# LayerNorm sums of the gMLP gate values: eight ones products on TensorE become one product of a block sum made by VectorE

**Profile.** One profiled execution on the slowest core, in us unless ns is written; L12 is line 12 of the kernel. 1 busy time (PEld: TensorE's weight loads), 2 busy tenths in 40 slices (PEclk: granted clock), 3 DMA queues, 4 the chain that ended last, 5 costly groups with the idle time before them and its releaser, 6 DMA issues.

```text
span 1393.8 us, 18198 instructions
## 1 busy us (share of the span) xinstructions
PE 1342.9 (96%) x7707; PEld 860.1 (62%) x7707; DVE 370.7 (27%) x825; ACT 178.1 (13%) x376; POOL 62.0 (4%) x87
## 2 busy tenths in 40 slices
PE   6999998999999999989999999999999999999986
PEld 5888887888888888758755534434343443444432
DVE  3535885321111016933300010201111011011112
ACT  1231324010001001042100000000000100100002
POOL 2003310000000102000000000000000000000000
PEclk9999999999999999999999999999999999999998
DMA  8536722564546333410999999999999999999994
GB/s 265 205 124 237 263 91 91 182 202 128 176 149 211 99 121 121 128 43 16 352 402 402 402 397 398 392 402 394 405 399 393 403 392 404 387 377 404 390 404 196
DMA packets 169666, 381.48 MB, mean 274 GB/s; under 512 B 7660, under 2 KB 63516, under 8 KB 169530
## 3 DMA queue, kind: packets, MB, share of 16 engines
q1 hardware_dynamic: 161571, 358.96, 69.5%
q0 software_dynamic: 3184, 11.40, 2.7%
q10 hardware_dynamic: 4834, 9.99, 2.2%
HBM read 372.41 MB, written 9.01 MB: 274 GB/s over the span
## 4 chain that ended last, share of the span: by engine, by line
PE 88%; DVE 6%; DMA 3%; SPq 1%; issue 1%; ACT 1%; ACTq 0%; DVEq 0%
PE ps L1711 30%; PE ps L2176 16%; PE ps L2241 13%; PE ps L2191 8%; PE ps L2201 4%; DVE region L1415 3%; PE ps L1937 3%; PE ps L2252 2%; DMA big<-in_moe_w_down_dram 1%; PE ps L2133 1%; PE ps L2095 1%; PE ps L2144 1%; PE ps L2218 1%; DMA big<-in_w_in_even_dram 1%; PE ps L1720 1%
## 5 line engine op out<-in xcount | busy, mean ns | idle before, releaser
L1711 PE MATMUL ps<-big 128*128 128x264 f32 x1376 | 314.9, 391 | 3.4 <-DMA big<-in_w_in_even_dram 3.4
L1711 PEld LDWEIGHTS ps<-big 128*128 128x128 f32 x1376 | 264.3, 193 | 50.2 <-DMA big<-in_w_in_even_dram 3.5
L2176 PE MATMUL ps<-big,region 128*64 128x384 f32 (+3 forms) x1200 | 217.7, 459 | 6.5 <-DMA big<-in_moe_w_gate_dram 3.5
L2176 PEld LDWEIGHTS ps<-big,region 128*64 128x64 f32 (+1 forms) x1200 | 115.5, 147 | 104.3 <-issue 62.1
L1711 PE MATMUL ps<-region,big 128*128 128x264 f32 x704 | 160.0, 390 | 3.7 <-ACT region L965 3.7
L2241 PE MATMUL ps<-big,region 128*64 128x512 f32 (+1 forms) x608 | 157.6, 609 | 2.2 <-DMA big<-in_moe_w_down_dram 1.6
L1711 PEld LDWEIGHTS ps<-region,big 128*128 128x128 f32 x704 | 134.4, 192 | 27.3 <-issue 4.1
L2191 PE MATMUL ps<-big,region 128*64 128x384 f32 (+1 forms) x720 | 111.0, 460 | 0.0
L2241 PEld LDWEIGHTS ps<-big,region 128*64 128x64 f32 (+1 forms) x608 | 50.5, 146 | 95.0 <-issue 91.3
L2191 PEld LDWEIGHTS ps<-big,region 128*64 128x64 f32 x720 | 51.3, 137 | 56.6 <-issue 49.0
L1626 DVE TENSOR_TENSOR region<-region,ps 128x384 f32<-128x384 f32 (+1 forms) x24 | 12.1, 520 | 225.5 <-PE ps L2176 225.5
(11 more groups left out here) (371 smaller groups left out, 1032.0 us busy)
## 6 DMA issues: line engine op xcount, KB each, us to landing
big<-in_moe_w_up_dram SPq DMA_DIRECT2D x48, 1536.0 KB
big<-in_moe_w_gate_dram SPq DMA_DIRECT2D x40, 1536.0 KB
big<-in_moe_w_down_dram SPq DMA_DIRECT2D x40, 1536.0 KB
big<-in_w_in_even_dram SPq DMA_DIRECT2D x10, 2048.0 KB
big<-in_moe_w_gate_dram SPq DMA_DIRECT2D x16, 1024.0 KB
big<-in_moe_w_up_dram SPq DMA_DIRECT2D x16, 1024.0 KB
big<-in_moe_w_down_dram SPq DMA_DIRECT2D x16, 1024.0 KB
region<-in_moe_w_gate_dram SPq DMA_DIRECT2D x8, 1536.0 KB
```

The costliest lines, as they stand in the source:

```text
L1711: ins = mm(ps[:, 0:T], w[:, c, cols:cols + P], src[:, c, :], start=c == 0, stop=c == nk - 1)
L2176: ins = mm(out, xg[:, 4 * j + c, 0:cap], w[:, c, r, :], start=j + c == 0, stop=j + c == 4)
```

**Old kernel.**

- median of 3 runs: 1396.18 us (1393.98 to 1398.44)
- the profiled execution, its own time: 1395.54 us
- its span: 1393.8 us
- TensorE matmuls, busy: 1342.9 us (96%)
- VectorE, busy: 370.7 us (27%)
- ScalarE, busy: 178.1 us (13%)
- GpSimd, busy: 62.0 us (4%)
- granted TensorE clock, mean: 0.986 of full speed

**Task.**

```python
def layernorm(x, g, b):
    mu = jnp.mean(xf, axis=-1, keepdims=True)
    var = jnp.mean(jnp.square(xf - mu), axis=-1, keepdims=True)
    y = (xf - mu) * lax.rsqrt(var + LN_EPS) * g + b
def chunk_gmlp(u, v, ln_g, ln_b, w_s, b_s):
    u = jax.nn.gelu(u)
    v = layernorm(jax.nn.gelu(v), ln_g, ln_b)
    ...
    mixed = jnp.einsum('gij,bcjgd->bcigd', ws, vp) + b_s
    return u * mixed, v
def even_mixer(...):
    z, xbc, dt_raw, u, v = jnp.split(h @ w_in, [s1, s2, s3, s4], axis=-1)
    ...   # short conv, SSD heads, gated norm on (z, xbc, dt)
    g_out, v_rows = chunk_gmlp(u, v, ...)
    mix = jnp.concatenate([y, g_out], axis=-1) @ w_out
```

**Patch.** For the mean, VectorE adds the eight gelu'd blocks into `rstd` after sample 2 (seven adds, each waiting for the one before), and TensorE multiplies that sum by the ones once. For the variance, VectorE adds the eight squared blocks into block 0 of SQ1, after the centring, and TensorE again makes one product. The seven-and-seven adds stand in VectorE's list, and `stat_one` waits for them at the places in TensorE's list where the eight products stood. The counts that `stat_two` waits for in later norms move by two.

```diff
             for k in range(5):
                 sample_in(k)
                 sample_out(k)
+                if k == 2:
+                    dve.wait_ge(sem("gv_ready"), 2)
+                    then(v.tensor_tensor(rstd[:, :], GV[:, 0, :], GV[:, 1, :], ALU.add))
+                    for c in range(2, DC):
+                        dve.wait_ge(sem("gv_ready"), c + 1)
+                        ins = v.tensor_tensor(rstd[:, :], rstd[:, :], GV[:, c, :], ALU.add)
+                        if c < DC - 1:
+                            then(ins)
+                        else:
+                            ins.then_inc(sem("sq_summed"), 1)
                 if k == 3:
                     layer_norm_mean("lnv_mean", GV, "gv_cent")
+                    for c in range(1, DC):
+                        dve.wait_ge(sem("vsq_ready"), c + 1)
+                        ins = v.tensor_tensor(SQ1[:, 0, :], SQ1[:, 0, :], SQ1[:, c, :], ALU.add)
+                        if c < DC - 1:
+                            then(ins)
+                        else:
+                            ins.then_inc(sem("sq_summed"), 1)
...
+            def stat_one(name, at, total):
+                pe.wait_ge(sem("stat_read"), STATS.index(name))
+                pe.wait_ge(sem("sq_summed"), at)
+                mm(STAT[:, 0:T], ones[:, :], total, start=True, stop=True).then_inc(sem("stat_full"), 1)
...
-                pe.wait_ge(sem("sq_summed"), k)
+                pe.wait_ge(sem("sq_summed"), 2 + k)
...
                     if s == 0 and j == 1:
-                        for c in range(DC):
-                            stat("lnv_mean", "gv_ready", 0, GV, c)
+                        stat_one("lnv_mean", 1, rstd[:, :])
                     if s == 1 and j == 0:
-                        for c in range(DC):
-                            stat("lnv_var", "vsq_ready", 0, SQ1, c)
+                        stat_one("lnv_var", 2, SQ1[:, 0, :])
```

**Estimate beforehand.** TensorE was taken to set the time where the change acts, with VectorE full there too. About 3 us of TensorE's delay stay, plus a quarter of a 2 us stall: 3.5 us more, 1399.7 us, range 1397.2 to 1402.6.

**Outcome.** The kernel now needs 0.69% more time.

| | before | changed |
|---|---|---|
| median, same chip | 1393.98 us (1393.21 to 1398.44, 7 runs) | 1405.94 us (1399.12 to 1409.23, 7 runs) |
| span of the profiled execution | 1393.8 us | 1398.4 us |
| mean granted TensorE clock in it | 0.986 | 0.988 |
| TensorE matmuls, busy | 1342.9 us | 1334.0 us |
| VectorE, busy | 370.7 us | 376.8 us |

The ratio is 1.0069 (95% interval 1.0051 to 1.0087): the change makes the kernel slower, by 0.0069 x 1394 = 9.6 us (the two medians alone differ by 12.0 us, the means of the seven runs by 9.6). Its profiled execution, 1400.19 us, is one of the quicker ones. The changed kernel's own runs are the longer, the lower the clock that TensorE was granted on average: 1399.12 and 1400.19 us at a mean of 0.988, 1402.07 at 0.985, 1405.94 and 1406.86 at 0.983, 1406.93 and 1409.23 at 0.981.

What follows compares the result with a forecast made beforehand.

Steps and rivals of the forecast that it cites:

- TensorE waits for VectorE's sum and loses time although it computes less: At the mean's product: TensorE arrives at 135.1 us, VectorE's sum at about 141.7; second u tiles start 3.3 us later.
- A quarter of such a stall: In VectorE's new adds: a stall beside GpSimd's work would add 2 us; a quarter of that was counted.
- The u tiles behind the pause run at full speed: After the mean's product, implied only: second u tiles start near 142.0 us, TensorE ends the fifth at about 152.8.
- The adds of the squares follow the centring at once: In VectorE's variance work: centring ends near 152.2 us and the adds of the squares near 155.4.
- VectorE falls 6.4 us behind and slack takes up most of it, 3 us stay: After the variance's adds: the 1.55 us pause before the mixing and the slack before it absorb most of VectorE's delay.
- What leaves TensorE: In both groups of ones products: seven products of 0.22 us leave each, 3.1 us of TensorE's work in all.
- the fastest case that was named: Adds overlap more waits and later state-space slack gives everything back; TensorE's saved 3.1 us show: 1393.1 us.

**Why the prediction was wrong.**

It forecast 3.5 us more, 1399.7 us with a range up to 1402.6 us. The kernel took 1405.94 us against 1393.98 us, 9.6 us more by the ratio (1.0069). The direction and the place were right, the size was not. (The forecast started from 1396.18 us, the median of three runs; that of seven is 2.2 us lower.)

The main cause of the measured outcome: the sum that TensorE's product now needs comes from VectorE, whose list is already full there, and TensorE stands still for 8.6 us in front of it; in that pause its clock falls to 1.2 GHz and stays low for some 6 us of work. With the pause filled by 17 useless products, and every wait and every add of the change left in place, the clock stayed at 2.4 GHz and the kernel was only 3.6 us slower than before (1398.39 against 1395.64 us, ratio 1.0026) instead of 9.6. So about 6 us of the loss hang on the clock behind the pause and about 3.6 us on VectorE's longer list. That both parts exist is shown; their sizes are rough. Within the stretch where the change acts the traces give the clock 2.8 us and VectorE's list 3.7.

- **TensorE waits for VectorE's sum and loses time although it computes less: right, and too small.** The prediction had TensorE wait from 135.1 us to 141.7, 6.6 us. It was 8.6 us. Seven dependent adds were put at 3.2 us and took 4.9, since one took 2.07 us in place of 0.43 while GpSimd ran an operation of 1.90 us on the sample state. A quarter of such a stall had been allowed for, on top of the one that a centring operation had before; it came in full, but it moved rather than being added, as the centring, which then met none, took 3.85 us in place of 5.04. The Trainium skill, page "SBUF — State Buffer", section "SBUF: two separate sides", says of the port pair that VectorE and GpSimd share that whoever starts first holds it for the whole instruction and "the other fully blocks", also where a VectorE operation with two inputs in SBUF meets a GpSimd one that reads SBUF; the trace agrees, the add started at 136.61 us and ended at 138.69, GpSimd's operation started at 136.48 and ended at 138.38.
- **The u tiles behind the pause run at full speed: this step failed.** It was not stated, but the sum had it: TensorE goes on at 142.0 us and is done with the fifth tile at 152.8, that is 10.8 us for three tiles, their price at 2.4 GHz. Two tiles alone took 9.54 us, where 7.1 was the price, and the ones product 1.22 in place of 0.68. TensorE's clock was granted at 0.54 and 0.53 of full speed from 136 to 147 us.
- **The adds of the squares follow the centring at once: failed for the same reason.** ScalarE makes the squares only after its gelu of the fourth u tile, which was late by the slow clock; VectorE idled for 2.7 us. With the pause filled that idle time was gone.
- **VectorE falls 6.4 us behind and slack takes up most of it, 3 us stay: right in kind, a little small, and without the clock.** VectorE came to its next sample, behind the adds of the squares, 6.7 us later with the clock held by the filling and 9.5 us later in the changed kernel. Counted from VectorE's first work on a sample to the mixing, the stretch grew by 3.8 us with the adds alone and TensorE's sixteen products back (1400.15 us, ratio 1.0042), by 3.7 us with the clock held, and by 6.5 us in the changed kernel.
- **What leaves TensorE was mis-sized.** Seven products out of each place were called 0.22 us each and 3.1 us in all. A product is two records of 0.223 us, so 3.1 us leave each place, 6.2 us in all. It did not move the forecast, because the pauses took the place of that work, but the fastest case that was named, 1393.1 us, should have been 3.1 us lower.
- **The two halves are not alike.** With the mean alone changed the kernel took 1403.92 us (ratio 1.0069), with the variance alone 1397.10 us (1.0015, interval 0.9997 to 1.0033). The prediction had TensorE 3.3 us late after the mean and still about 3 us late after the variance, so the variance cost TensorE nothing of its own, and that was right: with the variance alone changed TensorE waits 2.9 us in place of 3.1 us of products, and its clock holds.
- **What stays open.** The clock's 6.0 us are the difference of two losses that are themselves 7.1 to 12.1 us and 1.4 to 6.0 us; the intervals do not overlap, but leave some 3 us either way (an estimate from their widths). The traces show 2.8 us of it before the mixing, and where the rest is lost isn't known. A low clock near 228 us (32 records took 5.40 us in place of 3.77) can't be put down to this pause, since such a stretch also stood near there in the kernels with the adds alone and with 32 products as filling, which had the full clock from 132 to 160 us. The profiled executions of the changed kernel and of the one with the pause filled took the same, 1400.19 and 1400.04 us, as the second met a low clock from 108 to 117 us that the first did not; only the whole set of runs tells them apart. The changed kernel's slower executions, at a mean clock of 0.981 to 0.983, were not profiled.

**What to carry to other kernels.**

Work taken off a busy TensorE is no gain if what replaces it is a wait for a fuller engine: look at when the other engine reaches its new work, from its own rows, and not at how long that work is. A pause of TensorE must be priced with the first of the work behind it at half the clock, wherever a trace shows that such pauses lower it: with the same adds and the same sums to wait for, the change cost 3.6 us with TensorE kept busy and 9.6 us with it standing still. Where one engine has several small sums to take over, try them one by one: here the variance alone was nearly free and the mean carried the loss.

**What the runs showed of the hardware.**

- Pauses of 8.6, 8.7 and 9.5 us of TensorE each lowered its clock to 1.2 GHz for some 10 us, from inside the pause to about 6 us (4 us for the 9.5 us pause) behind the restart; pauses of 2.9 and 1.6 us in front of the variance's products did not.
- With the same pause filled to 7.7 of 8.7 us by products whose results are thrown away, the clock stayed at 2.4 GHz, and the kernel was quicker by 0.4% with more work in it (ratio to the kernel before 1.0026 in place of 1.0069).
- The kernel before also has a low stretch that the change doesn't touch (granted clock 0.62 from 108 to 117 us), and it comes and goes between executions: the profiled one of the changed kernel had 1.00 there, that of the kernel with the filled pause 0.62 again. With it VectorE's first work on a sample began at 121.5 to 122.4 us (four traces), without it at 116.1 to 118.7 us (four traces), so spans of single executions are a poor measure of a change of this size.
